# Spreading five vectors by DMA, dt in column groups, a later differential turn and residue-ordered copies in a hybrid decoder layer

### Which function is being tuned?

```python
def modulate(h, shift, scale):
    return h * (1.0 + scale[:, None, :]) + shift[:, None, :]

def differential_attention(q, k, v, lam, lam_init, subln_w):   # per 128-query block:
    sc = jnp.einsum("bqhd,bkhd->bhqk", q_blk, k).astype(jnp.float32) * scale
    pr = jax.nn.softmax(jnp.where(causal, sc, MASK_VALUE), axis=-1).reshape(b, h, 2, DIFF_QBLOCK, s)
    attn = pr[:, :, 0] - lam * pr[:, :, 1]
    o = jnp.einsum("bhqk,bkhe->bqhe", attn, vf)
    ...
    return rms_norm(o, subln_w) * (1.0 - lam_init)

def dilated_attention(q, k, v):       # groups (window, dilation): (128,1), (512,4), (2048,16)
    for g, (window, dil) in enumerate(DIL_PAIRS):
        def to_sub(t):                # tokens with the same residue modulo dil form a sequence
            return t.reshape(b, sub_len, dil, DIL_HPG, dh).transpose(0, 2, 1, 3, 4).reshape(b * dil, sub_len, DIL_HPG, dh)
        o, lse = banded_causal_attention(to_sub(q[:, :, hs]), to_sub(k[:, :, hs]), to_sub(v[:, :, hs]), window // dil)
    ...

# token mixer
(z, xbc, dt_raw, q_b, k_b, v_b, q_c, k_c, v_c, q_d, f_d, i_d, g_d, gate_logits) = jnp.split(h @ w_in, IN_OFFSETS, axis=-1)
dt = jax.nn.softplus(dt_raw.astype(f32) + dt_bias.astype(f32))          # dt_raw: 8 columns
gates = jax.nn.sigmoid(gate_logits.reshape(b, s, N_BRANCH, d))
return jnp.sum(gates * proj, axis=2) @ w_out

# layer
x = x + gate1 * token_mixer(modulate(rms_norm(x, norm_mix_w), shift1, scale1), ...)
x = x + gate2 * moe_ffn(modulate(rms_norm(x, norm_ffn_w), shift2, scale2), ...)
out = rms_norm(x, final_norm_w)       # shift1, scale1, gate1, shift2, scale2, gate2 = split(silu(c) @ w_ada + b_ada)
```

### What was edited?

Gate1, shift2, scale2 (with the norm's weight multiplied in) and gate2 are turned by one transpose into 32 rows of 128 after two of the last eight merges, copied by ScalarE, stored to DRAM by GpSimd's queue, and read back broadcast over the 128 partitions; the final norm's weight is broadcast straight from its input. The dt product has its weights as the stationary operand, in four column groups that work like the modulation rows, and a product with a 0/1 matrix adds the four groups up; the order of the first units becomes z, xbc_b, xbc_a, sum_dt. The turn of the differential output of tile i comes after the first head of tile i + 1, and its store by VectorE with the second head. Queries and keys of the two dilated groups are copied out of PSUM in the order of their residues, so that the score products read them without a stride; they wait for the copies of k, no longer for those of v.

```diff
-        PROJ = [("z", C_Z, 512, 4), ("xbc_a", C_XBC, 512, 4), ("xbc_b", C_XBC + 512, 264, 3),
+        PROJ = [("z", C_Z, 512, 4), ("xbc_b", C_XBC + 512, 264, 3), ("xbc_a", C_XBC, 512, 4), ("sum_dt", 0, 32, 1),
...
-                                                (32, 33), (33, 35), (35, 36), (36, 37), (37, 38), (38, 39), (39, 41), (41, 44))],
+                                                (32, 33), (33, 35), (35, 36), (36, 37), (37, 38), (38, 39), (39, 40), (40, 41), (41, 44))],
...
-                "xbc_b": [xbc_raw[:, 4, 3:3 + T], xbc_raw[:, 5, 3:3 + T], dt_raw],
+                "xbc_b": [xbc_raw[:, 4, 3:3 + T], xbc_raw[:, 5, 3:3 + T], ada_acc[1][:]], "sum_dt": [dt_raw],
...
+            pool.wait_ge(mod_rows_ready, 1)
+            pool.dma_start(mod_dram, rows[0:32, :]).then_inc(mod_stored, 16)
+            pool.wait_ge(mod_stored, 16)
+            pool.wait_ge(dl_out, NT)
+            for v, dst in ((0, bc_gate1), (1, bc_shift2), (2, bc_scale2), (3, bc_gate2)):
+                row = mod_dram[KD * v:KD * v + KD, :].rearrange("(a k) p -> a (k p)", a=1)
+                pool.dma_start(dst, row.to_broadcast([P, D])).then_inc(bc_loaded, 16)
+            pool.dma_start(bc_final, final_norm_w.rearrange("(a n) -> a n", a=1).to_broadcast([P, D])).then_inc(bc_loaded, 16)
...
+            def dt_rows(ps, w):
+
+                for r in range(2):
+                    for g in range(4):
+                        k = 4 * r + g
+                        mm = pe.matmul(ps[32 * g:32 * g + 32, :], w[:, k, 232:264], hT[:, k, :], start=(r == 0), stop=(r == 1))
+                return mm
...
+                elif name == "sum_dt":
+                    for a in range(NT):
+                        mm = pe.matmul(ps[:, 8 * a:8 * a + 8], ada_acc[1][:, P * a:P * a + P], dt_quarters[:], start=True, stop=True)
...
                 elif (name, m) == ("xbc_b", 2):
-                    for a in range(NT):
-                        for k in range(KD):
-                            mm = pe.matmul(ps[:, 8 * a:8 * a + 8], hT[:, k, P * a:P * a + P], w[:, k, 256:264],
-                                           start=(k == 0), stop=(k == KD - 1))
+                    mm = dt_rows(ps, w)
...
+            def turn_df_o():
+
+                for j in range(KB):
+                    mm = pe.transpose(bank[4][:, P * j:P * j + P], df_o[:, P * j:P * j + P], ident[:])
+                mm.then_inc(df_oT, 1)
...
-                if h == 0 and i:
+                if h == 1 and i:
                     pe.wait_ge(df_out, i)
...
+                if h == 0 and i:
+                    pe.wait_ge(df_ready, i)
...
-                if h == DIFF_H - 1:
-                    pe.wait_ge(df_ready, i + 1)
-                    for j in range(KB):
-                        mm = pe.transpose(bank[4][:, P * j:P * j + P], df_o[:, P * j:P * j + P], ident[:])
-                    mm.then_inc(df_oT, 1)
+                if h == 0 and i:
+                    turn_df_o()
+            emit(FILL["diff"][NT * DIFF_H])
+            pe.wait_ge(df_ready, NT)
+            pe.wait_ge(df_copied, NT * DIFF_H)
+            turn_df_o()
...
-                pe.wait_ge(proj_out, out_ready(f"v_b{g}"))
+                pe.wait_ge(proj_out, out_ready(f"k_b{g}"))
...
-                        mm = pe.matmul(bank[n % 4][:, P * c_:P * c_ + P], tokens_of(dl_q[:, j, :], g, a),
-                                       tokens_of(dl_k[:, j, :], g, a - 1 if prev else a), start=True, stop=True)
+                        key = a - 1 if prev else a
+                        mm = pe.matmul(bank[n % 4][:, P * c_:P * c_ + P], dl_q[:, j, P * a:P * a + P],
+                                       dl_k[:, j, P * key:P * key + P], start=True, stop=True)
...
-            emit(merges[3 * KD:])
+            emit(merges[3 * KD:3 * KD + 2])
             pe.wait_ge(mod_copied, 1)
-
-            for v, (src, c0) in enumerate(((mod, 16), (scale_ffn, 0), (mod, 24), (mod, 40), (cols, R_FIN))):
...
-                    for j in range(4):
-                        at_ = c0 + 4 * half + j
-                        mm = pe.matmul(bank[2 + q % 2][:, P * j:P * j + P], src[:, at_:at_ + 1].to_broadcast([P, P]), ident[:],
-                                       start=True, stop=True)
-                    mm.then_inc(row_spread, 1)
+            pe.transpose(bank[2][0:32, 0:P], mod[:, 16:48], ident[:]).then_inc(mod_turned, 1)
+            emit(merges[3 * KD + 2:])
...
+                        if name in RESIDUES:
+                            src, dst = src.rearrange("p (i r) -> p r i", r=4), dst.rearrange("p (r i) -> p r i", r=4)
...
             d(dve.memset(xbc_raw[:, :, 0:3], 0.0))
...
+            def df_store(i):
+
+                dve.wait_ge(df_oT, i + 1)
+                d(dve.tensor_scalar(branchT[:, 2 * KB:3 * KB, P * i:P * i + P],
+                                    bank[4][:].rearrange("p (j t) -> p j t", j=KB), sub_w, None, ALU.mult), df_out)
...
-            dve.wait_ge(row_ready, 10)
+            dve.wait_ge(bc_loaded, 16 * 5)
```

More of the change, by code:

```diff
@@ L95, in build @@
           w_router, router_bias, w_expert_gate, w_expert_up, w_expert_down, final_norm_w,
-          h2_dram, y_dram, stat_dram, weight_dram, out):
+          h2_dram, y_dram, stat_dram, weight_dram, mod_dram, out):
     x_dram = x.rearrange("a (i p) d -> p (a i) d", p=P)
@@ L128, in build @@
         quarters = sb("quarters", [P, 1])
+        dt_quarters = sb("dt_quarters", [P, 8])
         iota_exp = sb("iota_exp", [P, N_EXP])
@@ L143, in build @@
         ada_acc = [sb(f"ada_acc{i}", [P, 512]) for i in range(2)]
-        scale_ffn = sb("scale_ffn", [P, KD])
         hT = sb("hT", [P, KD, T])
@@ L247, in build @@
         merges = [("merge", t) for t in range(4 * KD)]
-        work = outputs(*(p[0] for p in PROJ[3:N_BEFORE]))
+        work = outputs(*(p[0] for p in PROJ[4:N_BEFORE]))
         FILL = {"ssd": [work[a:b] for a, b in ((0, 4), (4, 6), (6, 8), (8, 11), (11, 13), (13, 15), (15, 18), (18, 20), (20, 21), (21, 23))],
                 "diff": [work[a:b] for a, b in ((23, 24), (24, 25), (25, 26), (26, 27), (27, 29), (29, 30), (30, 31), (31, 32),
-                                                (32, 33), (33, 35), (35, 36), (36, 37), (37, 38), (38, 39), (39, 41), (41, 44))],
+                                                (32, 33), (33, 35), (35, 36), (36, 37), (37, 38), (38, 39), (39, 40), (40, 41), (41, 44))],
                 "hg": [merges[0:5]] + [merges[t:t + 1] for t in range(5, 16)],
@@ L404, in build @@
         merge_mul = sem("merge_mul")
-        x2_loaded, scale2_ready = sem("x2_loaded"), sem("scale2_ready")
-        row_spread, row_ready = sem("row_spread"), sem("row_ready")
+        x2_loaded, mod_turned, mod_rows_ready = sem("x2_loaded"), sem("mod_turned"), sem("mod_rows_ready")
+        mod_stored, bc_loaded = sem("mod_stored"), sem("bc_loaded")
         o_done, o_out = sem("o_done"), sem("o_out")
@@ L425, in build @@
         out_ready_, out_stored = sem("out_ready"), sem("out_stored")
+        RESIDUES = ("q_b1", "k_b1", "q_b2", "k_b2")
         TOKEN_MAJOR = {"z": 0, "v_c": 0, "i_d": 0, "g_d": 0, "v_b0": 0, "v_b1": 1, "v_b2": 2}
@@ L698, in project @@
                 ps = proj_ps[o % 2]
-                if name.startswith("sum"):
+                if name == "sum_dt":
+                    pe.wait_ge(proj_out, out_ready("xbc_b"))
+                elif name.startswith("sum"):
                     pe.wait_ge(proj_out, out_ready("ada" + name[3:]))
@@ L751, in emit @@
                         project(name, m)
-            emit(outputs("z", "xbc_a", "xbc_b"))
+            emit(outputs("z", "xbc_b", "xbc_a", "sum_dt"))
             emit(FILL["ssd"][0])
@@ L1111, in drain @@
                         act.wait_ge(proj_done, o + 1)
-                        act.activation(dst, proj_ps[o % 2][:, 0:dst.shape[-1]], ACT.Copy).then_inc(proj_out, 1)
+                        src = proj_ps[o % 2][:, 0:dst.shape[-1]]
+                        if name in RESIDUES:
+                            src, dst = src.rearrange("p (i r) -> p r i", r=4), dst.rearrange("p (r i) -> p r i", r=4)
+                        act.activation(dst, src, ACT.Copy).then_inc(proj_out, 1)
             def rows_copy(q):
@@ L1130, in _ @@
             act.wait_ge(h_ready, KD)
-            drain(outputs("z", "xbc_a", "xbc_b"))
+            drain(outputs("z", "xbc_b", "xbc_a", "sum_dt"))
             for t in range(6):
@@ L1193, in _ @@
                     act.activation(df_std, df_var, ACT.Sqrt).then_inc(std_ready, 1)
-            drain(DRAIN["diff"][-1])
+            drain(DRAIN["diff"][NT * DIFF_H] + DRAIN["diff"][-1])
             act.wait_ge(exp_arg, 2)
@@ L1256, in _ @@
                        .then_inc(dl_copied, 1)
[L1257 to L1263, removed]
+            drain(DRAIN["dil"][-1] + merges[3 * KD:3 * KD + 2])
+            act.wait_ge(mod_turned, 1)
+            act.activation(rows[0:32, :], bank[2][0:32, 0:P], ACT.Copy).then_inc(mod_rows_ready, 1)
+            drain(merges[3 * KD + 2:])
```

(17 more changed lines are left out.)

### What did one profiled run look like?

How to read it: one execution, slowest core, us unless ns; L and a number is a source line. 1 busy time by engine, 2 the same in 40 slices (tenths; PEclk the granted TensorE clock), 3 DMA queues, 4 the chain that set the end, 5 groups by cost and what they waited for, 6 DMA issues and landing times.

```text
span 1637.6 us, 14839 instructions
## 1 busy us (share of the span) xinstructions
PE 1455.2 (89%) x5423; PEld 727.9 (44%) x5423; DVE 432.4 (26%) x876; ACT 323.2 (20%) x625; POOL 83.0 (5%) x152
## 2 busy tenths in 40 slices
PE   5999998888799999999999999999983987798992
PEld 2454544433344555545465555644552432233330
DVE  2003334333454774301001023111254111011114
ACT  3013122222262331202202031100210111011112
POOL 2000000000000000000000010000001111111110
PEclk9999999998899999999999999999985999899996
DMA  9013222112131212112112122222117999998974
GB/s 360 28 64 142 103 103 88 52 66 103 54 113 39 78 39 88 54 52 103 52 52 87 54 54 65 82 87 90 58 51 294 393 418 420 419 388 330 394 296 161
DMA packets 89699, 244.47 MB, mean 149 GB/s; under 512 B 10176, under 2 KB 36016, under 8 KB 73904
## 3 DMA queue, kind: packets, MB, share of 16 engines
q1 hardware_dynamic: 80992, 233.09, 37.5%
q0 software_dynamic: 7744, 8.51, 1.5%
q10 hardware_dynamic: 912, 2.16, 0.3%
HBM read 267.79 MB, written 16.83 MB: 174 GB/s over the span
## 4 chain that ended last, share of the span: by engine, by line
PE 81%; DMA 8%; DVE 5%; ACT 3%; issue 1%; ACTq 0%; SPq 0%; DVEq 0%; POOL 0%; POOLq 0%
PE proj_ps L721 20%; PE proj_ps L738 14%; PE proj_ps L718 12%; PE bank L1040 9%; PE proj_ps L743 7%; DMA branchT<-in_w_expert_up 5%; PE bank L1055 4%; PE bank L990 3%; DMA w_ring<-in_w_in 1%; PE bank L1029 1%; PE bank L915 1%; PE bank L868 1%; PE proj_ps L647 1%; PE bank L816 1%; PE bank L937 1%
## 5 line engine op out<-in xcount | busy, mean ns | idle before, releaser
L721 PE MATMUL proj_ps<-hT,w_ring 128*128 128x512 f32 x736 | 327.2, 605 | 2.9 <-DMA w_ring<-in_w_in 2.9
L738 PE MATMUL proj_ps<-hT,w_ring 128*128 128x512 f32 x512 | 227.9, 598 | 0.9 <-DVE branchT L1625 0.9
L721 PEld LDWEIGHTS proj_ps<-hT,w_ring 128*128 128x128 f32 x736 | 141.9, 194 | 180.5 <-issue 176.4
L718 PE MATMUL proj_ps<-w_ring,hT 128*128 128x512 f32 x448 | 201.0, 608 | 6.6 <-DMA w_ring<-in_w_in 4.4
L738 PEld LDWEIGHTS proj_ps<-hT,w_ring 128*128 128x128 f32 x512 | 96.8, 192 | 117.1 <-issue 114.8
L718 PEld LDWEIGHTS proj_ps<-w_ring,hT 128*128 128x128 f32 x448 | 101.9, 229 | 103.4 <-issue 80.4
L743 PE MATMUL proj_ps<-branchT,w_ring 128*128 128x512 f32 x256 | 115.1, 592 | 0.0
L1112 ACT ACTIVATE arena<-proj_ps 128x512 f32<-128x512 f32 x70 | 41.5, 593 | 360.8 <-PE proj_ps L721 227.5
L1040 PE MATMUL bank<-hT,arena 128*64 128x512 f32 x192 | 92.5, 638 | 12.4 <-DMA branchT<-in_w_expert_up 12.4
L1040 PE MATMUL bank<-branchT,arena 128*64 128x512 f32 x192 | 92.5, 638 | 0.0
L1040 PE MATMUL bank<-w_ring,arena 128*64 128x512 f32 x384 | 86.9, 606 | 3.2 <-DMA w_ring<-in_w_expert_up 1.9
(11 more groups left out here) (395 smaller groups left out, 1337.7 us busy)
## 6 DMA issues: line engine op xcount, KB each, us to landing
w_ring<-in_w_in SPq DMA_DIRECT2D x18, 2048.0 KB, 7.7
w_ring<-in_w_expert_gate SPq DMA_DIRECT2D x24, 1024.0 KB
w_ring<-in_w_expert_up SPq DMA_DIRECT2D x24, 1024.0 KB
arena<-in_w_expert_down SPq DMA_DIRECT2D x24, 1024.0 KB
branchT<-in_w_expert_down SPq DMA_DIRECT2D x24, 1024.0 KB
w_ring<-in_w_ada SPq DMA_DIRECT2D x10, 2048.0 KB, 9.0
w_ring<-in_w_in SPq DMA_DIRECT2D x16, 1024.0 KB, 5.2
hT<-in_w_expert_gate SPq DMA_DIRECT2D x12, 1024.0 KB
```

Of the source, the lines that this page charges most:

```text
L718: mm = pe.matmul(ps[:], tokens_of(hT[:, k, :], TOKEN_MAJOR[name], m), w[:, k, :], start=(k == 0), stop=(k == KD - 1))
L721: mm = pe.matmul(ps[:], w[:, k, P * m:P * m + P], hT[:, k, :], start=(k == 0), stop=(k == KD - 1))
L738: mm = pe.matmul(proj_ps[0][:], g_slot[slot][:, k, c0:c0 + P], hT[:, k, :], start=(k == 0), stop=(k == KD - 1))
```

### How long did it take before?

| what | value |
|---|---|
| median of 3 runs | 1642.76 us (1639.0 to 1643.87) |
| the profiled execution | 1639.3 us, its span 1637.6 us |
| TensorE busy | 1455.2 us, 89% of the span |
| VectorE, ScalarE, GpSimd busy | 432.4, 323.2 and 83.0 us |
| chain that ended last | TensorE 81%, DMA 8%, VectorE 5%, ScalarE 3% |
| TensorE's mean granted clock | 0.949 of full speed |
| DMA | 244.47 MB |

### What was expected?

TensorE was taken to bound the kernel almost everywhere, in every stage touched. Savings of 8.7 + 4.9 + 8.4 + 2 + 10 + 4 = 38 us, less 4 us, gave 1609 us, between 1598 and 1624 us.

### Did it help?

The edit saved 2.5% of the run time.

The changed kernel takes 1600.52 us (median of 4 runs, 1600.15 to 1603.43) against 1642.07 us for the kernel before on the same chip (4 runs). The ratio is 0.9753, with a 95% interval of 0.9734 to 0.9772: 41 us less, 37 to 44. The profiled execution took 1600.15 us, its span is 1598.2 us, 39.4 us shorter than before.

A forecast was written before the change was run, and what follows sets the result against it.

The forecast's parts named there:

- dt: The dt product: 64 instructions at 8.32 us become sixteen wide at 2.4 us and eight short at 1.0 us, 4.9 us saved.
- The identity products: End of the merges: 80 products, 9.28 us, give way to one turn well under 1 us, 8.7 us saved.
- way to the other side: Five broadcasts, 2.6 MB, land after the merges, hold back the first output tile some 40 us: 1650 us; slower 0.04.
- The strided scores: Two strided groups of dilated scores, 7.90 us each, take 3.7 us with contiguous residues: 8.4 us saved in all.
- the waits for the copy of v: Dilated scores: waiting for k instead of v takes away another 2 us or so.
- The differential turn: Differential steps: a step's projection output covers the norm wait, 12.9 us in four pieces; 10 us plus 4 us saved.
- 10 us of idle time: Differential steps: of the 12.9 us wait for the norm, 10 us saved under a step's projection output.
- 4 us of clock: Sixteen wide instructions after a differential gap took 8.72 against 7.07 us; three or so of these go, 4 us saved.
- the 4 us held back: Taken off because VectorE's norm chain, now ahead of the next differential step's mixing, may make TensorE wait: 4 us.

### Why was the prediction right, and which term was off?

The main cause of the 41 us is that TensorE, which sets the time in every stage touched, has fewer and faster instructions and shorter gaps in four places. Their sum was forecast at 34 us. The traces give 9.0 to 10.3 us for dt (the product of the input with 8 columns of weights), 11.1 us for the differential stage, 11.0 us for the dilated scores and their waits and 7.6 us for spreading the five vectors by DMA, 39 to 40 us in all. Each part put alone into the kernel before gave 8.4, 8.5, 10.7 and 4.6 us by the whole kernel's time.

**The identity products: 8.7 us forecast, 7.6 us found.** These products spread the five vectors over the partitions; a spreading by DMA, early enough to cost nothing, was to replace them. The mechanism was right. The 40 products (80 instructions, which the forecast called 80 products; 9.28 us) left the chain, and one transpose came in, whose product the trace has at 0.27 us. They had hidden VectorE's last multiply and add behind the last merge; TensorE now waits 1.6 us for these. With this part alone, the time from the first dilated projection to the output projection went from 469.01 to 461.43 us. Timed as a whole that kernel gained 2.6 to 6.6 us, less than its chain shows; leaving this part alone out of the changed kernel cost 0.5%, 8 us, with some 4 us either way.

**The forecast's way to the other side was that the five broadcasts would land after the merges and hold back the first output tile by some 40 us. Nothing of it came.** ScalarE's copy of the turned rows started at 1053.1 us; the reads back were issued from 1058.6 to 1060.7 us and took 5.2 us in the median and at most 7.5 us; the output projection started at 1116.49 us, nearly 50 us after the last had landed. DMA was busy for 0.99 of the stretch from 1060 to 1066 us, and TensorE was busy throughout it at the full clock.

**dt: 4.9 us forecast, 9.0 to 10.3 us found. This is the term that was mis-sized.** The forecast priced the new instructions a little high (2.4 + 1.0 us, measured 1.85 + 0.79 us) and took the old ones, 64 narrow instructions of 8 moving columns, as just their 8.32 us. It left out what they did to the clock. While the 64 narrow instructions ran, TensorE counted as busy without a gap, and yet its granted clock over them was 0.83 in the trace of the kernel before and 0.60 in another, so a part of that time passed at 1.2 GHz and not at 2.4. In the five traces with the old product the narrow instructions took 8.27 to 11.30 us, and the 64 wide ones behind them 29.6 to 30.2 us; in the three traces with dt in groups those 64 took 27.71 us at a granted clock of 1.00. So some 2 us of the gain lie in instructions that the change doesn't touch. The narrow instructions and the wide ones behind took 38.0 us together in the kernel before and 39.3 us in the mean of the five traces, and their successors 30.35 us: 7.6 to 8.9 us less. The other 1.4 us, for which the forecast had no term, are a shorter wait for projection weights before the differential stage, 3.4 to 3.6 us in the five traces and 2.1 to 2.2 us in the three; its reason stays open. The Trainium skill, TensorE: Matmul & The Clock Gate, section What's actually happening, says that the gate follows how busy the engine has been; the profile's busy share does not bear that out here, since it was 100% while the clock fell, and the measured clock decides. With the new dt product and its order of units alone the kernel took 1629.8 us against 1638.9 us, a ratio of 0.9949.

**The strided scores: 8.4 us forecast for two groups of 32 instructions, 8.7 us found** (7.90 to 3.57 us each). Taking the pace of contiguous products of the same size as the price was right, and it didn't need to know which operand was to blame. Another 2.3 us were the waits for the copy of v, forecast at 2. The copies in residue order, strided reads of PSUM by ScalarE, stayed hidden: ScalarE has about 7 us for each, and its copies from PSUM around the first strided group, 8 of 11 of them strided, took 575 to 598 ns each, against 572 to 597 ns before. The Trainium skill, SBUF — State Buffer, section Door 1: The DMA port swizzle, says that SBUF has lines of 16 bytes and that each access which goes on to a new line pays. The strided operands here step by 16 bytes, four float32, and paid: a load took 332 ns in the median against 192 ns, which agrees.

**The differential turn: 10 us of idle time and 4 us of clock forecast, less 4 us that VectorE's chain might take back; 8.5 us of idle time and 2.7 us of busy time found with this part alone.** The part moves the turn and the store of a tile's output behind the next step's projection output. The net was close, 10 against 11.1 us, and the 4 us held back were needed. The 12.9 us of waiting for the norm of each tile went; 3.9 us came back as a wait for the mixing of the last tile. The forecast assumed that a projection output lies over every gap. At the first gap a modulation sum and row lay there, and that row waits for a copy which ScalarE makes only after the exponentials, so this gap stayed at 15.8 us from one wide output to the next. The forecast also counted three or so slow outputs behind a gap at 8.72 us and said 4 us; only two such outputs stood there, 8.72 and 8.62 us, which is 3.2 us. In the changed kernel they took 7.06 us each; two others, behind the waits for ScalarE's copy, went up from 7.06 and 7.07 us to 7.62 and 7.58 us.

**What stays open.** The gains of the four parts timed alone add to 32 us, each with an interval of 2 to 3 us either way, while the whole change gives 41 us, 37 to 44. The difference is a little more than these intervals allow together, and no run explains it. Three parts together, all but the spreading, gave 32.5 us where their single gains add to 27.6 us, within the intervals. The sum by stages (39 to 40 us) agrees with the whole. The 2.2 us less in the experts between the two traces are no part of it: traces of eight kernels have 372.8 to 375.1 us there, whichever parts they hold.

### What carries over to other kernels?

- Where TensorE ends the chain in every stage, price each part by the start-to-start pace of its instructions in the chain, and add what lies beyond its own lines: the clock of the instructions behind it, and the waits that it used to cover.
- Work moved over a gap covers it only if nothing in that work waits for the engine that ends the gap; look at what stands at each single gap, not at the mean.
- If a strided operand is made contiguous for TensorE, make both so where the moving operand is narrow: with 128 columns one alone gave 0.2 to 0.4 us of 4.3 us (one run), while under 512 columns a strided stationary operand cost nothing. The engine that copies out of PSUM anyway could do it for nothing here.

### What did the runs show of the hardware?

- Products with 8 moving columns, issued without a gap and 100% busy by the profile, brought the granted clock over their stretch to 0.60 to 0.84, and the same 64 instructions took 8.27 to 11.30 us in different runs.
- A float32 product of 128 by 128 by 128 with operands at a step of 16 bytes runs at 247 ns an instruction, with the stationary one alone at 242 ns, with the moving one alone at 234 ns (one run for these two), with neither at 112 ns.
- Under products with 512 moving columns a stationary operand at a step of 16 bytes cost no time: its loads took 308 ns against 190 ns, and 64 instructions took 27.48 us either way.
- ScalarE copied 512 columns out of PSUM at a step of four float32 in at most 598 ns, as long as contiguous ones.
- Five broadcasts of 4 KB to 128 partitions through GpSimd's queue, 2.6 MB, were issued within about 2 us, landed in at most 7.5 us each, and cost TensorE nothing under six merges.
